# A hybrid convolution and attention step on eight cores: two diagonal-block buffers, an earlier first norm, residual places of their own, and value products as two column tiles

## The chip, the cores and the metric

The kernel runs on all 8 cores of one Trainium2 chip (two dies of four cores). All cores run the same program on their own share of the data. The metric is the time on the device of the slowest core, in microseconds; what is compared is the median of several runs. Profiles show one execution on its slowest core.

## The reference

Four layers, each x = x + gate * Mixer(modulated norm of x); then one last norm. Layers 0 and 2 use a convolution branch, layers 1 and 3 attention. The width is 1024, with 16 heads of 64. There are 16 prompts of 256 tokens, and 4 requests of 2048 tokens on a grid of 32 rows by 64 columns.

```python
def conv_branch(h, ...):
    a, b, z = split(h @ w_in, 3)
    u = depthwise_conv_31(a * sigmoid(b)) + dw_b
    u = silu(layer_norm(u)) * silu(z)
    return u @ w_out

def attention(h, ...):                       # latent tokens
    q, k, v, z = split(h @ w_in, 4)
    p = softmax([q k_window + bias, q k_ctx])  # 8 x 16 window, 512 cached keys
    out = p_window v_window + p_ctx v_ctx
    return (out * silu(z)) @ w_out

# each layer: shift, scale, gate = split(silu(c) @ ada_w + ada_b, 3)
#             x = x + gate * mixer(rms_norm(x) * (1 + scale) + shift)
```

Prompts go through the same layers, with full attention within a prompt; their keys and values are returned too.

## The kernel before

Each core takes half of one request's latent tokens, with a margin that shrinks from layer to layer, and two prompts. Tokens lie on the free axis and features on the partitions, in eight chunks of 128 features. Token tiles 0 to 3 are latent tokens, 4 and 5 the two prompts. One list of steps (`Rota.order`, line 226) is written out by hand; each engine's program walks the list and takes the steps that it has work for, so the order of the list is the order of each engine's queue. Semaphores carry all other dependences.

**Weights.** `with_loads` (line 157) places the weight loads in that list. There are four buffers `WB`, and load w stands behind the last step that uses weight w - 4. POOL issues them, and waits there until the buffer is free (line 905).

**Start.** SP loads three tiles of x, POOL the first weights. Four adaLN blocks (`ada_step`) are multiplied, then come the heads of the norms of tiles 0 and 1 (`norm_head`: squares on ACT, sums on TensorE at line 1048, the power on POOL at line 913), and the tail of tile 0 (`norm_tail`: the spread on TensorE at line 1057, scaling on VectorE at line 1503, shift on ACT at line 1302 into `HT`). At line 901 POOL waits for tile 2 of x before load 5.

**Convolution layer** (`conv_layer`, line 336). For each chunk n: two projections and their product (GLU, line 1068), a regrouping of the stream through DRAM by SP (`ub`, lines 859 and 831), the convolution as matmuls against diagonal blocks (line 1078), the way back through DRAM into `GC` (`ob`, lines 869 and 877), squares of the result on POOL (`lsq`, line 936) and their statistics on TensorE (`lst`, line 1092). The diagonal blocks of a chunk are built by POOL (`dg`, line 928) in one buffer `DG` from the taps `DWV`, two buffers that SP fills (line 852). Some adaLN blocks of later layers are multiplied behind each chunk. The gates z (line 1113) fill in for the GLU of the last two chunks. Then come normalisation, gates, and the output product with the residual (lines 1145 and 1572).

**Attention layer** (`na_layer`, line 482). For each chunk n (two heads): keys `kk` (line 1155), queries `q` and gates `s` (line 1166), and for an even n values `v` and `vp` of two chunks (lines 1177 and 1188). The list is made by `items` (line 444). Items of chunk n + 1 are slipped in between the units of chunk n. A unit is 64 queries of two heads: scores (lines 1200 and 1214 to 1216), maximum on VectorE (line 1598), exponential on ACT (line 1437), division (line 1609), a DMA transpose of the context part by SP (line 885), a transpose of the window part on TensorE (line 1224), the value product `V` on TensorE (lines 1239 to 1252) for a pair of units, and `E`, the evacuation times the gate on VectorE (lines 1621 and 1634). The value product multiplies the values of both heads with the probabilities of both heads and leaves half of the result unused. Prompt keys and values leave through two buffers `KO` (ACT line 1406, POOL lines 999 and 1008), which are free again when they have landed in the output. Before them in POOL's queue stand the copies of values into windows (`vwin`, line 991).

**End.** `out_na` (line 601) slips the output product of the attention layer in between the last units. Residual tiles go through three places `XT` (line 737) that ACT loads (line 819); a place is free again when its tile has been stored.

Of the kernel before, what the change touches and what calls it, by code (L numbers as in the profile page):

```python
# [156 lines left out]
def with_loads(steps, nw):  # L157
# [12 lines left out]
    later = []  # L170
    for k, s in enumerate(steps):
        while later and any(p["idx"] == s.get("w") for p in later):
            out.append(later.pop(0))
# [12 lines left out]
class Rota:  # L186
# [39 lines left out]
    def order(self):  # L226
# [217 lines left out]
    def items(self, i, n):  # L444
# [24 lines left out]
        for ti in range(len(Q_TILES[i])):  # L469
            out.append(dict(k="s", i=i, n=n, ti=ti, w=wb))  # L470
        out.append(dict(k="s", i=i, n=n, ti=-1, w=wb))
# [129 lines left out]
    def out_na(self, i, units, npair):  # L601
# [3 lines left out]
        tiles = [(4, 0), (5, 1), (0, 0), (1, 1), (2, 2), (3, 0)]  # L605
# [5 lines left out]
        for idx, (ti, xb) in enumerate(tiles):  # L611
# [9 lines left out]
            head, tail = [], []  # L621
            if prev is not None:
# [15 lines left out]
            if prev is not None and idx + 1 < len(tiles):  # L638
# [8 lines left out]
def build_program(known=None):  # L647
# [40 lines left out]
    with ExitStack() as st:  # L688
# [49 lines left out]

        VW, VP = [], []
# [26 lines left out]
        DGF = area(77312, 10240)  # L766
        DG = DGF.rearrange("p (g d m) -> p g d m", g=8, d=5)

# [38 lines left out]
        def load_tile(eng, waiter, s):  # L807
# [5 lines left out]
            if e == 0 or e == 2:  # L813
                if xb == 2:
# [6 lines left out]
        def sp_program(sync):  # L821
# [18 lines left out]
            for s in steps:  # L840
# [8 lines left out]
                elif k == "dg" and 1 <= s["n"] < NCH - 1:  # L849
                    i, m = s["i"], s["n"] + 1  # L850
                    sp.wait_ge(("dg", i, m - 2))
                    sync.dma_start(out=DWV[m % 2], in_=dwv_d[i // 2, m]).then_inc(*up16("dwv%d" % (m % 2), ("dwv", i, m)))
# [36 lines left out]
        def pool_program(pool):  # L889
            po = Waiter(pool, S)  # L890
            pool.dma_start(out=IDB[:], in_=ident_d).then_inc(*up16("idb", ("idb",)))
            for s in steps:
                k = s["k"]
                if k == "wload":
# [5 lines left out]
                    elif idx == NWB + 1:  # L900
                        po.wait_ge(("xl", -1, 2))
# [19 lines left out]
                elif k == "dg":  # L921
                    i, n = s["i"], s["n"]
                    po.wait_ge(("dwv", i, n), ("mk",))
                    if n == 0:
# [3 lines left out]
                    pool.tensor_tensor(out=DGF.rearrange("p (v m) -> p v m", m=16), in0=DWV[n % 2].unsqueeze(2).to_broadcast([128, 320, 16]),  # L928
# [85 lines left out]
        def pe_program(tensor):  # L1014
# [6 lines left out]
            for s in steps:  # L1021
# [49 lines left out]
                elif k == "conv":  # L1071
# [5 lines left out]
                    for q in range(5):  # L1077
                        mm = tensor.matmul(PS(bank[0])[:, 0:w - 4], lhsT=DG[:, g, q, :], rhs=u8[:, g, q:q + w - 4], start=(q == 0), stop=(q == 4))  # L1078
# [706 lines left out]
```

## Time and profile before

| | us |
|---|---|
| median of 3 runs | 2087.37 (2085.21 to 2103.17) |
| the profiled execution's own time | 2075.81 |
| its span on the slowest core (core 5) | 2074.2 |
| the eight cores' spans | 2042.9 to 2074.2 |

The page of the profile gives for that core: TensorE busy 80% of the span with 12,268 matmuls, VectorE 55% (2,320 instructions), ACT 47%, POOL 29%.

Layer 0 takes about the first 510 us, layer 1 the time to 1030, layer 2 to 1490, layer 3 the rest. Two things are to be kept in mind. Matmuls are pipelined and their ends are modelled, so the cost of one in a row of equal ones is the distance between starts and not its duration. And a wait for several things is put down to the one that came last.

### The profile page before, as it was taken

How to read it: one execution, taken by the hardware profiler on the slowest of the kernel's cores; microseconds unless marked ns; L12 is line 12 of the kernel's file. 1: busy time of each engine (PE TensorE's matmuls, PEld its weight loads, DVE VectorE, ACT ScalarE, POOL GpSimd, SP SyncE). 2: the span in 40 equal slices, each digit the busy share in tenths (PEclk: the TensorE clock that was granted, in tenths of full speed). 3: DMA queues.
4: the chain of work that ended last, by engine and by line, in shares of the span. 5: the costliest groups of instructions: out<-in, count | busy, mean ns of one | idle time of the engine just before them, and what ended most of it. 6: DMA issues, size and time to landing. Idle time of an engine off the chain costs nothing.

```text
span 2074.2 us, 39588 instructions; the slowest of 8 cores (2042.9 to 2074.2 us)
## 1 busy us (share of the span) xinstructions
PE 1665.5 (80%) x12268; PEld 1090.7 (53%) x12268; DVE 1138.0 (55%) x2320; ACT 968.6 (47%) x2072; POOL 606.8 (29%) x667
## 2 busy tenths in 40 slices
PE   1597978878789979798777989698868879888675
PEld 1454545556446555464555555466635546464454
DVE  0352223665377877777773324056536766768553
ACT  0531123444467766776563212145436656667321
POOL 1133664332514131141001355542251314140000
PEclk9998988987899999999898999789788989899866
DMA  8739774576465574767646588425446676764423
GB/s 154 186 95 177 174 145 128 138 141 135 105 100 103 97 121 82 108 111 94 131 126 149 126 171 179 101 85 139 119 88 95 101 105 100 113 102 77 115 82 102
DMA packets 330906, 248.98 MB, mean 120 GB/s; under 512 B 224976, under 2 KB 303056, under 8 KB 325584
## 3 DMA queue, kind: packets, MB, share of 16 engines
q0 software_dynamic: 35088, 95.22, 27.1%
q1 hardware_dynamic: 245696, 91.85, 23.5%
q10 hardware_dynamic: 49920, 59.38, 8.8%
q8 instruction: 107, 1.75, 0.4%
q14 instruction: 95, 0.78, 0.2%
HBM read 207.79 MB, written 54.59 MB: 126 GB/s over the span
## 4 chain that ended last, share of the span: by engine, by line
PE 44%; DMA 19%; issue 11%; DVE 11%; ACT 6%; POOL 5%; SPq 3%; DVEq 1%; ACTq 0%; POOLq 0%
DMA ARENA<-ARENA 7%; PE PS L1145 6%; PE PS L1068 5%; PE PS L1166 5%; PE PS L1155 3%; PE PS L1177 3%; PE PS L1113 2%; DMA WB<-ada_w 2%; PE PS L1078 2%; DMA ARENA<-xs 2%; DMA ARENA<-dwv 2%; PE PS L1048 2%; DVE ST L1598 2%; PE PS L1216 2%; PE PS L1057 2%
## 5 line engine op out<-in xcount | busy, mean ns | idle before, releaser
L1437 ACT ACTIVATE ARENA<-PS,ST 128x896 bf16<-128x896 f32 (+1 forms) x296 | 291.1, 984 | 180.5 <-DVE ST L1598 85.0
L1598 DVE TENSOR_REDUCE ST<-PS 128x1 f32<-128x896 f32 (+1 forms) x296 | 313.6, 1059 | 61.8 <-PE PS L1216 58.0
L1145 PE MATMUL PS<-GT,WB 128*128 128x256 bf16 (+3 forms) x1536 | 252.6, 323 | 31.5 <-DVE ARENA L1572 21.1
L1068 PE MATMUL PS<-HT,WB 128*128 128x400 bf16 (+3 forms) x1152 | 224.2, 356 | 2.8 <-ACT HT L1302 1.8
L1166 PE MATMUL PS<-HT,WB 128*128 128x512 bf16 (+1 forms) x896 | 202.6, 372 | 15.8 <-ACT SQ L1406 15.8
L1145 PEld LDWEIGHTS PS<-GT,WB 128*128 128x128 bf16 x1536 | 159.1, 108 | 105.5 <-issue 49.2
L991 POOL DMA_DIRECT2D ARENA<-GT x256 | 139.5, 564 | 197.4 <-ACT GT L1361 184.0
L1609 DVE TENSOR_SCALAR ARENA<-ARENA,ST 128x896 bf16<-128x896 bf16 (+2 forms) x424 | 160.7, 398 | 35.5 <-DVE ST L1604 0.5
L1214 PE MATMUL PS<-ARENA,IDB 128*128 128x384 bf16 (+1 forms) x296 | 99.2, 335 | 100.6 <-ACT ARENA L1437 52.9
L928 POOL TENSOR_TENSOR ARENA<-ARENA,MK 128x5120 bf16<-128x5120 f32 x16 | 142.3, 8894 | 128.7 <-DMA ARENA<-dwv 79.3
L1068 PEld LDWEIGHTS PS<-HT,WB 128*128 128x128 bf16 x1152 | 113.3, 100 | 104.9 <-issue 12.8
L1420 ACT ACTIVATE ARENA<-PS 128x384 bf16<-128x384 f32 (+1 forms) x296 | 137.1, 464 | 67.1 <-PE PS L1224 66.7
L1572 DVE SCALAR_TENSOR_TENSOR ARENA<-PS,GATE,ARENA 128x256 f32<-128x256 f32 (+3 forms) x192 | 123.8, 654 | 81.4 <-DMA ARENA<-xsd 47.8
L913 POOL TENSOR_TENSOR RS<-NV,NEGH 64x4 f32<-64x4 f32 (+4 forms) x30 | 30.5, 1017 | 437.5 <-DVE NV L1488 437.5
L1302 ACT ACTIVATE HT<-T,MODS 128x256 bf16<-128x256 f32 (+4 forms) x192 | 96.7, 560 | 105.1 <-DVE T L1503 105.0
L1166 PEld LDWEIGHTS PS<-HT,WB 128*128 128x128 bf16 x896 | 84.8, 99 | 91.2 <-issue 21.3
L1245 PE MATMUL PS<-ARENA 128*128 128x256 bf16 (+1 forms) x608 | 98.3, 288 | 41.6 <-DMA ARENA<-ARENA 33.1
L1113 PE MATMUL PS<-HT,WB 128*128 128x400 bf16 (+2 forms) x768 | 123.1, 319 | 5.9 <-DVE ARENA L1572 3.0
L1155 PE MATMUL PS<-HT,WB 128*128 128x400 bf16 (+2 forms) x640 | 126.0, 346 | 0.0
L1216 PE MATMUL PS<-ARENA 128*128 128x512 bf16 x296 | 122.3, 413 | 0.0
L1311 ACT ACTIVATE T<-PS 128x432 f32<-128x432 f32 (+3 forms) x72 | 38.4, 533 | 179.0 <-PE PS L1068 178.9
L1283 ACT ACTIVATE SQ<-ARENA 128x1024 bf16<-128x1024 f32 (+4 forms) x60 | 72.1, 1237 | 103.0 <-DMA ARENA<-xs 55.8
(113 smaller groups left out, 2824.6 us busy)
## 6 DMA issues: line engine op xcount, KB each, us to landing
WB<-ada_w POOLq DMA_DIRECT2D x18, 1024.0 KB, 11.3
ARENA<-GT POOLq DMA_DIRECT2D x176, 48.0 KB, 2.8
ARENA<-tm POOLq DMA_DIRECT2D x16, 480.0 KB, 5.9
ARENA<-xs SPq DMA_DIRECT2D x4, 1616.0 KB, 13.5
ARENA<-xs ACTq DMA_DIRECT2D x4, 1600.0 KB, 11.1
xsd<-ARENA ACTq DMA_DIRECT2D x4, 1600.0 KB, 8.5
WB<-cab POOLq DMA_DIRECT2D x6, 1024.0 KB, 10.9
ARENA<-ada_w POOLq DMA_DIRECT2D x24, 256.0 KB, 4.7
```

Of the source, the lines that this page charges most:

```text
L928: pool.tensor_tensor(out=DGF.rearrange("p (v m) -> p v m", m=16), in0=DWV[n % 2].unsqueeze(2).to_broadcast([128, 320, 16]), in1=MK[:].unsq ...
L991: pool.dma_start(out=VW[d % 2][32 * r:32 * r + 32, y, rb0:rb0 + m, :], in_=VN[p0:p0 + 32, at:at + 2 * m - 1:2, :]).then_inc(*up16("vwin%d" ...
L1068: mm = tensor.matmul(PS(bank[0])[:, :nt], lhsT=WB[w % NWB][:, c, col0:col0 + 128], rhs=HT[:, c, t0:t0 + nt], start=(c == 0), stop=(c == NC ...
L1113: mm = tensor.matmul(PS(bank[0])[:, :nt], lhsT=WB[w % NWB][:, c, (m % 4) * 128:(m % 4 + 1) * 128], rhs=HT[:, c, t0:t0 + nt], start=(c == 0 ...
L1145: mm = tensor.matmul(PS(bank[0])[:, :nt], lhsT=WB[w % NWB][:, n, (m % 4) * 128:(m % 4 + 1) * 128], rhs=rhs, start=(n == 0), stop=(n == NCH ...
L1155: mm = tensor.matmul(PS(bank[0])[:, :nt], lhsT=WB[w % NWB][:, c, (n % 2) * 128:(n % 2) * 128 + 128], rhs=HT[:, c, t0:t0 + nt], start=(c == ...
L1166: mm = tensor.matmul(PS(bank[0])[:, :nt], lhsT=WB[w % NWB][:, c, col0:col0 + 128], rhs=HT[:, c, t0:t0 + nt], start=(c == 0), stop=(c == NC ...
L1216: mm = tensor.matmul(ps[:, 0:512], lhsT=q, rhs=KC[n % 2], start=True, stop=True)
L1420: scalar.activation(out=PT[:, x["vs"] % 3, x["half"], 4:4 + m, :], in_=PS(bank[0])[:, 0:128 * m].rearrange("p (c m) -> p c m", m=128), fun ...
L1437: scalar.activation(out=P[u % 4][:, 0:x["nk"]], in_=ps[:, 0:x["nk"]], func=AF.Exp, bias=STT[u % 4][:, 0:1], scale=1.0, accum_out=STT[u % 4 ...
L1598: vector.reduce_max(out=STT[u % 4][:, 0:1], in_=ps[:, 0:x["nk"]], axis=AX.X, negate=True).then_inc(*up("max", ("max", u)))
L1609: vector.tensor_scalar(out=p, in0=p, scalar1=STT[u % 4][:, 8 + q:9 + q], scalar2=None, op0=ALU.mult).then_inc(*up("pn", *([("pn", u)] if q ...
```

## The change

- The head of the first tile's norm comes ahead of the four adaLN blocks. Loads 5 to 7 are held until the tail of that norm (a step `go`), and POOL no longer waits for tile 2 of x there.
- There are two buffers of diagonal blocks; the second lies where residual tile 1 lies in other stages. Block n + 2 is built behind convolution n. Its taps are loaded from ACT's queue, no longer from SP's. Squares of chunk n - 1 come ahead of convolution n. Three gate groups in place of five and four stand in the last two chunks. adaLN blocks are dealt out by rounding down.
- In the list of an attention chunk prompt keys come first, and prompt values stand on either side of the queries.
- In layer 3 four residual places lie in `HT`; their loads wait for the projections only.
- The value product is made for each head by itself: 64 stationary columns at column 0 or 64 of the array, 64 moving columns for each unit, both heads into the same columns of PSUM on the two halves of its partitions. One evacuation serves both heads.

```diff
@@ with_loads
     for k, s in enumerate(steps):
+        if s["k"] == "go":
+            out, held, gone = out + held, [], True
...
+            elif not gone and w > NWB:
+                held.append(dict(k="wload", idx=w, part=0, parts=1))
@@ order
+        yield from self.norm_head(-1, 0, 0)
         for _ in range(4):
             yield self.ada_step()
-        for ti in range(2):
-            yield from self.norm_head(-1, ti, ti)
+        yield from self.norm_head(-1, 1, 1)
@@ conv_layer
             yield from self.norm_tail(-1, 0, 0)
+            yield dict(k="go")
...
-        yield dict(k="dg", i=i, n=0, xu=self.xuser[2])
+        for n in range(2):
+            yield dict(k="dg", i=i, n=n, xu=self.xuser[2 - n])
...
-            if n >= 2:
-                yield dict(k="lsq", i=i, n=n - 2)
...
-                yield from itertools.islice(zs, 5 if n == 6 else 4)
+                yield from itertools.islice(zs, 3)
             if n >= 2:
                 yield dict(k="lst", i=i, n=n - 2, bsum=bsum, bsq=bsq)
-            if n == NCH - 1:
+            if n >= 1:
                 yield dict(k="lsq", i=i, n=n - 1)
             yield from self.conv(i, n)
-            if n + 1 < NCH:
-                yield dict(k="dg", i=i, n=n + 1, xu=None)
+            if n + 2 < NCH:
+                yield dict(k="dg", i=i, n=n + 2, xu=None)
             todo = [a for a in self.ada if a[0] <= i + 1]
-            for _ in range(-(-len(todo) // (6 - n)) if n < 6 else 0):
+            for _ in range(len(todo) // (6 - n) if n < 6 else 0):
                 yield self.ada_step()
-        yield from itertools.islice(zs, 3)
+        yield from itertools.islice(zs, 4)
@@ items
+        self.ko += 1
+        out.append(dict(k="kk", i=i, n=n, ti=-1, w=wa, ko=self.ko))
         for ti in range(len(K_TILES[i])):
             out.append(dict(k="kk", i=i, n=n, ti=ti, w=wa))
...
-        for ti in range(len(Q_TILES[i])):
-            out.append(dict(k="q", i=i, n=n, ti=ti, w=wb))
-        out.append(dict(k="q", i=i, n=n, ti=-1, w=wb))
-        self.ko += 1
-        out.append(dict(k="kk", i=i, n=n, ti=-1, w=wa, ko=self.ko))
-        if n % 2 == 0:
-            for h in range(2):
+        for h in range(2):
+            if n % 2 == 0:
                 self.ko += 1
                 out.append(dict(k="vp", i=i, n=n, h=h, w=wa, ko=self.ko))
...
+            if h == 0:
+                out += [dict(k="q", i=i, n=n, ti=ti, w=wb) for ti in list(range(len(Q_TILES[i]))) + [-1]]
@@ out_na
-        tiles = [(4, 0), (5, 1), (0, 0), (1, 1), (2, 2), (3, 0)]
+        tiles = [(4, 0), (5, 1)] + ([(0, 0), (1, 1), (2, 2), (3, 0)] if i == 1 else [(t, 3 + t) for t in range(4)])
...
+            if i == 3 and idx < 4:
+                yield dict(need=need, cost=0, steps=[self.xload(i, idx, 3 + idx, after=(("projdone", i),))])
@@ load_tile
-                if xb == 2:
+                if xb >= 1:
                     waiter.wait_ge(("convdone", e, 7))
@@ sp_program
-                elif k == "dg" and 1 <= s["n"] < NCH - 1:
-                    i, m = s["i"], s["n"] + 1
-                    sp.wait_ge(("dg", i, m - 2))
...
@@ pool_program
-                    elif idx == NWB + 1:
-                        po.wait_ge(("xl", -1, 2))
...
-                        po.wait_ge(("convdone", i, n - 1))
+                        po.wait_ge(("convdone", i, n - 2))
@@ pe_program, the value product of units (that of prompts likewise)
-                        lo = 128 * x["slot"]
+                        at = 64 * x["slot"]
                         for c in range(4):
-                            tensor.matmul(ps[:, lo:lo + 128 * len(xs)], lhsT=VC[n % 2][:, c, :], rhs=PT[:, v, 0:len(xs), c, :],
-                                          start=(c == 0), stop=False)
+                            for h in range(2):
+                                lo = 64 * h
+                                tensor.matmul(ps[lo:lo + 64, at:at + 64 * len(xs)], lhsT=VC[n % 2][:, c, lo:lo + 64],
+                                              rhs=PT[:, v, 0:len(xs), c, lo:lo + 64], start=(c == 0), stop=False,
+                                              tile_position=((0, lo) if lo else None))
...
@@ act_program
+                elif k == "dg" and s["n"] >= 2:
+                    i, m = s["i"], s["n"]
+                    ac.wait_ge(("dg", i, m - 2))
+                    scalar.dma_start(out=DWV[m % 2], in_=dwv_d[i // 2, m]).then_inc(*up16("dwvn%d" % (m % 2), ("dwv", i, m)))
@@ dve_program
+                    vector.tensor_tensor(out=g, in0=v, in1=g, op=ALU.mult).then_inc(*up("evac", key, ("bank", *bank)))
```

## Rows read from the trace of the kernel before

**Rows 1.** Busy time in stretches: us, then each engine busy (instructions), clock, DMA, GB/s

```profile
684.70:744.00 59.30, 47.78 (x344) 28.48 (x341) 48.43 (x100) 41.20 (x99) 7.22 (x13) 0.97 0.67 109
744.00:809.10 65.10, 59.62 (x477) 41.47 (x478) 48.37 (x99) 45.73 (x108) 23.26 (x41) 1.00 0.57 101
1930.00:2074.00 144.00, 96.64 (x778) 73.42 (x776) 65.22 (x151) 31.28 (x51) 6.04 (x6) 0.74 0.32 94
```

**Rows 2.** TensorE's waits, 120 to 340, then 1140 to 1350: total us, times, longest

```profile
PE PS L1092 <- POOL ARENA L936: 18.3, 4, 8.1
PE PS L1029 <- DMA WB<-ada_w: 11.5, 1, 11.5
PE PS L1092 <- POOL ARENA L936: 28.2, 5, 9.0
```

**Rows 3.** VectorE's waits from 1930; then the chain of waits: start, us, what

```profile
DVE ARENA L1572 <- DMA ARENA<-xsd: 30.3, 4, 10.5
...
1960.01 4.79 DMA yp<-ARENA
1964.86 5.44 DMA ARENA<-xsd
```

**Rows 4.** Instructions in order of time, near 60 us: start, us, engine, line

```profile
59.26 2.91 PE L1048 MATMUL PS<-ONE,SQ 128*101 128x1 bf16 x32 [10.72 <-ACT SQ L1283]
61.48 0.53 POOL L905 DMA_DIRECT2D WB<-cab  x1 [34.27 <-DMA ARENA<-xs]
64.38 2.00 PE L1057 MATMUL PS<-IDF,RS 101*128 101x101 f32 x8 [2.21 <-POOL RS L913]
```

**Rows 5.** Block builder, squares, the taps' load, three gate groups

```profile
L928 POOL TENSOR_TENSOR ARENA<-ARENA,MK x16: 8873/8894/8920, 129.4 to 1313.5; 128x5120 bf16<-128x5120 f32 x16
L936 POOL TENSOR_TENSOR ARENA<-GT 128x2160 bf16<-128x2160 bf16 x8 | 30.4, 3794 | 16.9 <-DMA GT<-od 14.6 <-PE PS L1092 2.2
DMA to landing us min/median/max: 2.3/10.2/20.6
316.92 4.22 PE L1113 MATMUL PS<-HT,WB 128*128 128x400 bf16 x24
```

**Rows 6.** Instructions in order of time, 156 to 181 us

```profile
156.24 0.59 POOL L905 DMA_DIRECT2D WB<-cab  x1
164.28 0.53 POOL L905 DMA_DIRECT2D WB<-ada_w  x1 [6.92 <-PE PS L1068]
180.63 0.99 PE L1029 MATMUL PS<-SCT,WB 128*128 128x2 bf16 x32 [11.48 <-DMA WB<-ada_w]
```

**Rows 7.** TensorE's waits at layer 3's start, 1500 to 1545

```profile
PE PS L1166 <- ACT SQ L1406: 11.0, 1, 11.0
```

**Rows 8.** Weight parts on POOL in order of time; the chain after them

```profile
1565.57 2.13 POOL L905 DMA_DIRECT2D WB<-nwa  x4
1571.45 2.28 POOL L905 DMA_DIRECT2D WB<-nwb  x4 [3.76 <-PE PS L1166]
...
1573.18 11.64 DMA ARENA<-ARENA
```

**Rows 9.** A value set of two units, in order of time

```profile
719.49 0.60 PE L1245 MATMUL PS<-ARENA 128*128 128x256 bf16 x4
719.93 0.50 PE L1252 MATMUL PS<-ARENA 128*128 128x128 bf16 x6
720.26 0.33 PE L1214 MATMUL PS<-ARENA,IDB 128*128 128x384 bf16 x1
```

**Rows 10.** Norm sums with 64 stationary columns between full ones, in order of time

```profile
102.73 1.18 PE L1068 MATMUL PS<-HT,WB 128*128 128x400 bf16 x6
103.84 1.17 PE L1048 MATMUL PS<-ONE,SQ 128*64 128x1 bf16 x32
104.95 0.51 PE L1068 MATMUL PS<-HT,WB 128*128 128x400 bf16 x2
```

**Rows 11.** Groups of instructions by line and form: busy us, mean ns

```profile
L1634 DVE TENSOR_TENSOR GT<-PS,GT 64x256 bf16<-64x256 f32 x144 | 60.4, 419 | 17.5 <-PE PS L1252 14.9 <-issue 0.3
```

More of the change, by code:

```diff
@@ L459, in items @@
                 out.append(dict(k="vwin", i=i, n=n, part=1))
-        for ti in range(len(Q_TILES[i])):
-            out.append(dict(k="q", i=i, n=n, ti=ti, w=wb))
-        out.append(dict(k="q", i=i, n=n, ti=-1, w=wb))
-        self.ko += 1
-        out.append(dict(k="kk", i=i, n=n, ti=-1, w=wa, ko=self.ko))
-        if n % 2 == 0:
-            for h in range(2):
+        for h in range(2):
+            if n % 2 == 0:
                 self.ko += 1
                 out.append(dict(k="vp", i=i, n=n, h=h, w=wa, ko=self.ko))
-        for ti in range(len(Q_TILES[i])):
-            out.append(dict(k="s", i=i, n=n, ti=ti, w=wb))
-        out.append(dict(k="s", i=i, n=n, ti=-1, w=wb))
+            if h == 0:
+                out += [dict(k="q", i=i, n=n, ti=ti, w=wb) for ti in list(range(len(Q_TILES[i]))) + [-1]]
+        out += [dict(k="s", i=i, n=n, ti=ti, w=wb) for ti in list(range(len(Q_TILES[i]))) + [-1]]
         return out
@@ L637, in out_na @@
                 yield dict(need=need, cost=1, steps=steps, ring=ring)
-            if prev is not None and idx + 1 < len(tiles):
+            if i == 1 and prev is not None and idx + 1 < len(tiles):
                 nti, nxb = tiles[idx + 1]
@@ L737, in build_program @@
         XT = [area(a, 12928).bitcast(F32).rearrange("p (c t) -> p c t", c=NCH) for a in (0, 16384, 76672)]
+        XT += [HT[:].rearrange("p c t -> p (c t)")[:, 4096 * k:4096 * k + 4096].bitcast(F32).rearrange("p (c t) -> p c t", c=NCH)
+               for k in range(4)]
         VW, VP = [], []
@@ L765, in build_program @@
         AQ = [area(a, 2048) for a in (12928, 29312)]
-        DGF = area(77312, 10240)
-        DG = DGF.rearrange("p (g d m) -> p g d m", g=8, d=5)
+        DGF = [area(a, 10240) for a in (77312, 16384)]
+        DG = [x.rearrange("p (g d m) -> p g d m", g=8, d=5) for x in DGF]
         def ht_keys(i, t0, n, c):
@@ L1077, in pe_program @@
                     for q in range(5):
-                        mm = tensor.matmul(PS(bank[0])[:, 0:w - 4], lhsT=DG[:, g, q, :], rhs=u8[:, g, q:q + w - 4], start=(q == 0), stop=(q == 4))
+                        mm = tensor.matmul(PS(bank[0])[:, 0:w - 4], lhsT=DG[n % 2][:, g, q, :], rhs=u8[:, g, q:q + w - 4], start=(q == 0), stop=(q == 4))
                     mm.then_inc(*up("conv", ("conv", i, n, g), ("convdone", i, n)))
@@ L1236, in pe_program @@
                         pe.wait_ge(("vp", i, d, x["p"]))
+                        rhs = PT[:, v, 0, :, :].rearrange("p (q k) m -> p q k m", k=2)
                         for kc in range(2):
-                            rhs = PT[:, v, 0, :, :].rearrange("p (q k) m -> p q k m", k=2)[:, :, kc, :]
-                            mm = tensor.matmul(ps, lhsT=VP[d % 2][:, 2 * x["p"] + kc, (n % 2) * 128:(n % 2) * 128 + 128], rhs=rhs,
-                                               start=(kc == 0), stop=(kc == 1))
+                            for h in range(2):
+                                lo = 64 * h
+                                vcol = (n % 2) * 128 + lo
+                                mm = tensor.matmul(ps[lo:lo + 64, 0:256], lhsT=VP[d % 2][:, 2 * x["p"] + kc, vcol:vcol + 64],
+                                                   rhs=rhs[:, :, kc, lo:lo + 64], start=(kc == 0), stop=(kc == 1),
+                                                   tile_position=((0, lo) if lo else None))
                     else:
                         pe.wait_ge(("vc", i, n), ("vwin", i, d, 0), ("vwin", i, d, 1))
-                        lo = 128 * x["slot"]
+                        at = 64 * x["slot"]
                         for c in range(4):
-                            tensor.matmul(ps[:, lo:lo + 128 * len(xs)], lhsT=VC[n % 2][:, c, :], rhs=PT[:, v, 0:len(xs), c, :],
-                                          start=(c == 0), stop=False)
+                            for h in range(2):
+                                lo = 64 * h
+                                tensor.matmul(ps[lo:lo + 64, at:at + 64 * len(xs)], lhsT=VC[n % 2][:, c, lo:lo + 64],
+                                              rhs=PT[:, v, 0:len(xs), c, lo:lo + 64], start=(c == 0), stop=False,
+                                              tile_position=((0, lo) if lo else None))
                         for y in xs:
-                            lo = 128 * y["slot"]
+                            at = 64 * y["slot"]
                             blocks = [0, 1] if y["b"] == 0 else [y["b"] - 1, y["b"], y["b"] + 1]
@@ L1251, in pe_program @@
                                 kp = 32 * min(4, V_ROWS[i] - 4 * rb)
-                                mm = tensor.matmul(ps[:, lo:lo + 128], lhsT=VW[d % 2][0:kp, y["cb"], rb, (n % 2) * 128:(n % 2) * 128 + 128],
-                                                   rhs=PT[0:kp, v, y["half"], 4 + lc, :], start=False, stop=(y is xs[-1] and lc == len(blocks) - 1))
+                                for h in range(2):
+                                    lo = 64 * h
+                                    vcol = (n % 2) * 128 + lo
+                                    mm = tensor.matmul(ps[lo:lo + 64, at:at + 64], lhsT=VW[d % 2][0:kp, y["cb"], rb, vcol:vcol + 64],
+                                                       rhs=PT[0:kp, v, y["half"], 4 + lc, lo:lo + 64], start=False,
+                                                       stop=(y is xs[-1] and lc == len(blocks) - 1),
+                                                       tile_position=((0, lo) if lo else None))
                     mm.then_inc(*up("value", *[("value", y["u"]) for y in xs], ("vset", x["vs"]), ("pairdone", i, n)))
```

30 lines of the change are left out of this document (10 added, 20 removed).

## Prediction

> **What bounds the kernel now.** I read the busy time of stages first (the view of stretches), then what ended TensorE's idle time in each stage, then the chain of work that ended last, and last single instructions in order of time. No engine bounds the whole span, so each stage is read by itself.
>
> In the attention layers one stretch is the time from one chunk's first prompt scores to the next. The stretches come in two kinds [rows 1]. In 744.0 to 809.1 TensorE is busy 59.6 of 65.1 us: the items of an even chunk (values, keys, queries, gates) are slipped in between units, and TensorE is the bound. In 684.7 to 744.0 it is busy 47.8 of 59.3 us: an odd chunk has fewer items, they run out, and the rest goes at the pace of a loop through scores, maximum, exponential and transpose. VectorE has 48.4 us of work in either, so it bounds neither. From 1930 to the end TensorE is busy 96.6 of 144 us at a granted clock of 0.74 [rows 1].
>
> In the convolution loops TensorE stands still for two reasons [rows 2]: for the squares of a chunk on POOL (18.3 us in layer 0, 28.2 in layer 2) and once for an adaLN weight block (11.5 us). At the end it stands still behind VectorE, which waits 30.3 us for residual tiles: a store of one tile, then the load of the next into the same place, 4.79 and 5.44 us one behind the other [rows 3].
>
> **First norm ahead.** Before, POOL reached the power for token tile 0 only after a weight load that it held back to 61.48, so the spread of the first norm started at 64.38 [rows 4]. After, that power comes ahead of the adaLN blocks. But the sums of tile 1 still stand in front of the spread on TensorE and end at 62.17 [rows 4]. So only 64.4 - 62.2 = 2.2 us can be gained; three weight loads now start after that point and run beside a tile load, which can take it back. I take 2 (0 to 4).
>
> **Two diagonal-block buffers.** A block takes POOL 8.89 us, squares 3.79 us [rows 5]. Before, one block per chunk starts after the convolution of the chunk ahead of it, and squares two chunks back are queued behind it on POOL; this is the wait of [rows 2]. After, block n + 2 is made after convolution n, and squares of chunk n - 1 stand ahead of convolution n, with a whole chunk of TensorE work to cover them. Their tap load moves from SP, where it came behind 16 other transfers of the chunk, to ACT; there it waits for a block that convolution n has already used, so nothing behind it on ACT is held, and its issue (half a microsecond, as for POOL's in [rows 4]) is hidden by the matmuls. But it is no longer a chunk early: it is started in the same slot as its block, and such a load took 2.3 to 20.6 us, 10.2 in the middle [rows 5]. With 10.2 the block ends 19 us after convolution n, and is needed only two chunks on: covered. Not covered is the end, where six gate matmul groups and one convolution stand between convolution 5 and the statistics of its squares: three groups took 4.2 us [rows 5], so with the convolution taken as one triple about 13 us, against 10.2 + 8.9 + 3.8 = 23. That leaves 10 us here and some 3 us at each of two neighbours. In layer 2 this is 28 - 16 = 12, plus matmuls that no longer run at the low clock behind each stall: 17 (10 to 24).
>
> In layer 0 the adaLN blocks are also dealt out by rounding down, so the last two stages carry two each. The last one's weight buffer comes free only with the last GLU of that stage, and two other blocks stand ahead of it in POOL's queue, which themselves wait for the diagonal block. It is the pattern that made the 11.5 us: three loads behind one another, the first issued at 156.2 and the third at 164.3, whose product starts at 180.6, 24 us after the first issue [rows 6]. There the diagonal block started at once; now it starts after a tap load of about 10 us, so I expect a wait of 11.5 + 10 = 21 us (13 with 2.3, 31 with 20.6), under which the late squares are hidden. The old 18.3 + 11.5 = 30 us become about 21, and low-clock matmuls behind three stalls are saved (some 2 us each): 15 (4 to 23).
>
> **Order of the projections.** At the start of layer 3 TensorE waits 11.0 us for an evacuation that itself waits for a cache write, because POOL issues 32 window copies (line 991) ahead of the prompt keys [rows 7]; layer 1 has the same with less. After, prompt keys go first and lie between the two halves of these copies, and prompt values are spread over the list. I take 9 of the 11 and 4 in layer 1: 13 (6 to 16). Also, weights of keys and values come free five items earlier in an odd chunk. Before, both weight bursts were issued within 8 us (1565.6 and 1571.5) and a transpose took 11.64 us from 1573.2 [rows 8]; apart they hurt less. There are six such stretches: 6 (0 to 18).
>
> **Value products as two column tiles.** Six 128-column products take 0.33 us and a set of two units 0.77 us, so a 128-column product costs 0.055 us and hides its weight load [rows 9]. After, such a set has 8 products of 128 and 12 of 64 moving columns, with 64 stationary columns. The only rows with 64 stationary columns are the norm sums: 32 of them in 1.17 us, some 0.032 us for each load and product [rows 10]. That form has edges: the matmuls ahead go at 0.168 us each (six in 1.18, two in 0.51), so the next could start at 103.74 and starts at 103.84; behind, 32 steps end at 104.87 and the next starts at 104.95: 0.10 + 0.08 us [rows 10]. The Trainium skill, TensorEngine Tiling (Array Packing), section Tiling Modes, has the reason: a change of tiling mode, not of tile, drains the engine. By that rule each set pays both edges, as I count; were it a change of tile only, the sum would be 25 us lower.
>
> If the load sets the pace: 20 x 0.032 + 0.18 = 0.82, 0.05 us more than now. If nothing overlaps between tiles: 8 x 0.055 + 12 x 0.032 + 0.18 = 1.00, 0.23 more. If pairs run side by side: 4 x 0.055 + 6 x 0.032 + 0.18 = 0.59, 0.18 less. Nearest is the first; I take 0.10, since its row has one tile alone. By the code there are 13 sets a chunk in layer 1 and 10 in layer 3, 184 in all; three quarters fall where TensorE bounds: 184 x 0.75 x 0.10 = 14 us lost (32 lost to 25 gained). The evacuations become one of 128 partitions in place of two of 64: 112 fewer, each 0.42 us [rows 11], 47 us of VectorE. It bounds neither kind of stretch, so most is worth nothing; a step off the loop where TensorE idles: 5 (0 to 12). Net 9 lost.
>
> **Own residual places.** In layer 3 the four sample tiles get places in the normed input, dead once the last projection is done; nothing is left for their loads to wait for. Two store-load pairs of 10.2 us and one more load alone, about 26 us by [rows 3], go; tile 2 may also start before the last unit, and TensorE, no longer stopped for 10 us at a time, should keep the high clock: 30 (20 to 42). The same edit makes the second residual load of the even layers wait for the convolutions, as the third did already: nothing, as ACT reaches it behind gate work that follows them.
>
> **Sum.** 2 + 17 + 15 + 13 + 6 - 9 + 30 = 74 us. Against the profiled execution's 2075.8 that is 2002; the median of the runs lies 11.6 us above that execution, so I say 2013.
>
> **Rivals.**
> (a) The forecast, 1985 to 2040: 0.56.
> (b) The convolution stalls only change their name (tap load and adaLN block in place of squares): the 32 us go, 2045. For it: a tap load of 20.6 us has happened [rows 5]. Against: blocks are a chunk ahead. 0.17.
> (c) The tiles run side by side, so the set costs 0.59: the 14 us lost become 25 won, 1974. The Trainium skill, same page and section, says that tiles load and multiply in parallel. By the traces: the load alone goes at 0.032, half the pace that this needs in pairs. 0.14.
> (d) Little moves: the stalls stay as in (b), products cost 0.23 us more (18 us further), and the end gains its lower bound: about 2073, within 1%. 0.08.
> (e) Slower than before: the two edges of a set cost far more than at the norm sums. The other terms give 88, so it decides from 88 / (184 x 0.75) = 0.64 us a set, against 0.18 seen; at 0.8 it is 2110. For it: sets stand alone between full-array work, 184 times. Against: a drain lasts as long as a matmul's tail, seen both ways. 0.05.
>
> **Numbers.** The range 1970 to 2060 takes in (a), (b) and half of (c), and leaves out 0.2. One per cent, 21 us, is about what a measurement of this kernel can tell from no change. Faster by more than that (below 2066): 0.87; within: 0.08; slower: 0.05.
>
> **What would show it.** The wait for squares should fall below 10 us in each even layer, and a wait for an adaLN block of about 20 us should stand near the end of layer 0's loop. A set of two units should take 0.8 to 0.9 us against 0.77, and product evacuations should be 112. VectorE's wait for residual tiles at the end should be near zero, and the stretch from the last chunk's prompt scores should shorten by about 30 us. The start should be 2 us earlier, no more. I am wrong if TensorE's busy time in even-chunk stretches moves by more than 3 us, if the granted clock in attention falls by a tenth, or if the end is bound by its own matmuls so that the loads were cover.

## The result and the profile after

The changed kernel takes 2011.7 us (median of 4 runs, 2001.7 to 2022.0) against 2087.4 us (median of 3) of the kernel before beside it; the ratio of the means is 0.9617, 95% interval 0.953 to 0.970. The profiled execution took 2007.2 us, its slowest core (core 6) spans 2005.3 us, and the mean over the eight cores went from 2057.0 to 1992.1 us. Medians and ratios are of fast runs, those within 1.5% of the fastest of their kernel and without a die that lags at a lower granted clock; a_first below shows lower clocks on cores 4 to 7 of its profiled execution, so its stages are compared on cores 0 to 3.

I cut both profiled executions at the same instructions and took the mean over eight cores, so that one core's luck drops out: starts of the first spread of the first norm, of the first projection behind the last spread of that norm (in layer 2: of the first projection; the table calls both the first conv chunk), of line 1102 (the turn of a layer's statistics, behind its loop), and of the first prompt scores of the first and the last chunk. This table is worked out from the records; us, "gain" is before minus after:

```
stage                                    before   after   gain   forecast
to the spread of the first norm            63.1    61.4    1.6    2
from there to the first conv chunk         55.5    60.9   -5.4    0
layer 0: chunks, loop, to statistics      212.1   203.0    9.1   15
to the first scores of layer 1            218.7   213.0    5.7    4
layer 1: seven stretches of chunks        437.7   450.3  -12.6   } -3 (bursts 6,
layer 3: seven stretches of chunks        376.1   370.9    5.2   }  products -9)
out of layer 1, into layer 2              136.0   134.9    1.0    0
layer 2: chunks, loop, to statistics      210.6   192.1   18.5   17
to the first scores of layer 3            188.0   176.6   11.4    9
last chunk and end                        159.2   129.0   30.3   30
sum                                      2057.0  1992.1   64.9   74
```

The waits that answer to [rows 2] come first: TensorE's waits by releaser on core 6, from 110 to 340 and from 1170 to 1330 us (total us, times, longest).

```profile
PE PS L1029 <- DMA WB<-ada_w: 23.5, 1, 23.5
PE PS L1068 <- ACT HT L1314: 2.2, 1, 2.2
...
PE PS L1078 <- ACT ARENA L1333: 6.3, 1, 6.3
PE PS L1092 <- POOL ARENA L936: 2.5, 1, 2.5
```

On this core the wait for squares is gone from layer 0 and 2.5 us in layer 2 (0.4 and 6.0 us on the mean over the cores); one long wait for an adaLN block stands in layer 0. Next the end, VectorE's waits from 1875 us on, against [rows 3]:

```profile
DVE NV L1504 <- PE PS L1048: 14.0, 6, 4.9
DVE HT L1588 <- PE PS L1145: 13.1, 16, 1.6
DVE ARENA L1588 <- PE PS L1145: 7.9, 7, 3.3
```

No wait for a residual tile is left. Next the attention layers, where the table shows the surprise: a stretch with the items of an odd chunk and one with those of an even chunk, in layer 1 on core 6 (columns as in [rows 1]).

```profile
672.00:742.70 70.70, 50.69 (x443) 28.21 (x448) 44.57 (x92) 41.92 (x99) 7.22 (x13) 0.86 0.67 92
742.70:806.90 64.20, 58.61 (x576) 38.69 (x586) 44.58 (x91) 45.90 (x108) 23.23 (x41) 0.97 0.58 102
```

TensorE's waits in layer 1, from 520 to 1005 us:

```profile
PE PS L1214 <- ACT ARENA L1453: 32.9, 37, 2.9
PE PS L1251 <- DMA ARENA<-ARENA: 24.8, 9, 5.8
```

And the product evacuations, by line, against [rows 11] (busy us, mean ns; idle before and its releasers):

```profile
L1643 DVE TENSOR_TENSOR GT<-PS,GT 128x256 bf16<-128x256 f32 x112 | 44.9, 401 | 14.5 <-PE PS L1262 9.5 <-PE PS L1242 4.4
```

Evacuations are 112, as counted, and VectorE is busy 44.6 us in a stretch in place of 48.4 [rows 1]. But the odd stretch is 70.7 us long (66.1 on the mean over the cores, 61.7 before), and value products wait 24.8 us for transposes. Last, two value sets of two units in layer 3, instructions in order of time, against [rows 9]:

```profile
1705.58 0.41 PE L1251 MATMUL PS<-ARENA 128*64 128x128 bf16 x8
1705.83 0.35 PE L1262 MATMUL PS<-ARENA 128*64 128x64 bf16 x12
1706.11 0.34 PE L1214 MATMUL PS<-ARENA,IDB 128*128 128x384 bf16 x1
...
1711.55 0.41 PE L1251 MATMUL PS<-ARENA 128*64 128x128 bf16 x8
1711.79 0.35 PE L1262 MATMUL PS<-ARENA 128*64 128x64 bf16 x12
1712.08 0.34 PE L1214 MATMUL PS<-ARENA,IDB 128*128 128x384 bf16 x1
```

From the first product to the next matmul it is 0.53 us, against 0.77.

### The profile page after: what moved, and what is told of

Its sections match the earlier page's. It is cut to its first block, busy times and chain, and to the rows that moved or that the text cites. A ratio compares the mean times of both kernels' runs of the same rounds, so it can differ in the third digit from the quotient of the medians.

```text
span 2005.3 us, 42324 instructions; the slowest of 8 cores (1980.1 to 2005.3 us)
## 1 busy us (share of the span) xinstructions
PE 1601.0 (80%) x13626; PEld 1030.4 (51%) x13764; DVE 1065.6 (53%) x2208; ACT 968.5 (48%) x2072; POOL 607.0 (30%) x667
## 3 DMA queue, kind: packets, MB, share of 16 engines
q0 software_dynamic: 35088, 95.22, 29.2%
## 4 chain that ended last, share of the span: by engine, by line
PE 50%; DMA 20%; issue 9%; DVE 9%; ACT 7%; POOL 3%; SPq 1%; ACTq 1%; DVEq 0%; another core or an unknown queue 0%; POOLq 0%
DMA ARENA<-ARENA 11%; PE PS L1068 10%; PE PS L1145 7%; PE PS L1113 5%; PE PS L1166 4%; PE PS L1155 4%; PE PS L1177 3%; PE PS L1078 3%; DMA WB<-ada_w 3%; DMA ARENA<-xs 2%; DVE ST L1614 2%; PE PS L1048 2%; PE PS L1214 2%; PE PS L1057 2%; ACT SQ L1295 2%
## 5 line engine op out<-in xcount | busy, mean ns | idle before, releaser
L1145 PE MATMUL PS<-GT,WB 128*128 128x256 bf16 (+3 forms) x1536 | 247.3, 319 | 30.0 <-DVE ARENA L1588 16.5
L1436 ACT ACTIVATE ARENA<-PS 128x384 bf16<-128x384 f32 (+1 forms) x296 | 137.3, 465 | 60.5 <-PE PS L1224 60.1
L1588 DVE SCALAR_TENSOR_TENSOR ARENA<-PS,GATE,ARENA 128x256 f32<-128x256 f32 (+3 forms) x160 | 109.2, 689 | 50.6 <-PE PS L1145 30.3
L1533 DVE TENSOR_TENSOR ARENA<-PS,T 128x400 bf16<-128x400 f32 (+2 forms) x56 | 50.6, 903 | 129.6 <-ACT T L1323 129.6
L1620 DVE RECIPROCAL ST<-ST 128x1 f32<-128x1 f32 (+1 forms) x328 | 51.8, 158 | 121.3 <-ACT ARENA L1453 111.3
L1519 DVE SCALAR_TENSOR_TENSOR T<-ARENA,AMOD,PS 128x256 f32<-128x256 f32 (+4 forms) x192 | 95.0, 548 | 38.8 <-PE PS L1057 35.2
## 6 DMA issues: line engine op xcount, KB each, us to landing
WB<-cab POOLq DMA_DIRECT2D x6, 1024.0 KB, 10.9
```

The lines of the kernel that those rows point to most:

```text
L1145: mm = tensor.matmul(PS(bank[0])[:, :nt], lhsT=WB[w % NWB][:, n, (m % 4) * 128:(m % 4 + 1) * 128], rhs=rhs, start=(n == 0), stop=(n == NCH ...
L1436: scalar.activation(out=PT[:, x["vs"] % 3, x["half"], 4:4 + m, :], in_=PS(bank[0])[:, 0:128 * m].rearrange("p (c m) -> p c m", m=128), fun ...
```

## The experiments

Names beginning with b are the kernel before with one part of the change, names beginning with a the changed kernel with one part undone or altered. Stage times are means over the cores, as in the table. The kernel before beside them took 2080.4 to 2085.7 us.

**Products or projection order: which part costs layer 1 its 12.6 us?** Four kernels, each with one of the two parts. b_tiles takes the value branch and its evacuation over, a_notiles takes them back; b_order takes the function `items` over, a_oldorder takes it back.

```
 b_tiles / a_notiles: the change of lines 1234 to 1268 (matmuls) and 1630 to 1643 (evacuation), alone / undone
-  tensor.matmul(ps[:, lo:lo + 128 * len(xs)], lhsT=VC[n % 2][:, c, :], ...)
+  for h in range(2):
+      tensor.matmul(ps[lo:lo + 64, at:at + 64 * len(xs)], lhsT=VC[n % 2][:, c, lo:lo + 64], ..., tile_position=...)
 b_order / a_oldorder: the change of items(), alone / undone
-  v, k0..k3, q, q(prompt), k(prompt), vp0, vp1, s, s(prompt)
+  v, k(prompt), k0..k3, vp0, q, q(prompt), vp1, s, s(prompt)
```

> The kernel before with the value products as two column tiles and one evacuation, nothing else. In the changed kernel a two-unit set lasts 0.53 us to the next product against 0.85 before, 152 such sets, while the eight chunks of layer 1 together became 12.6 us longer and those of layer 3 5.2 us shorter (means over the cores). Theory T (the tiles bring nothing themselves: what they save comes back as a lower granted clock and as waiting for the softmax loop): within 8 us of the kernel before, with a clock in layer 1 lower by about 0.05 than before. Theory O (the tiles bring their 152 x 0.32 us where TensorE bounds, some 34 us, and the new order of the projections gives it back): about 2060 us, 30 us faster than before.

> The kernel before with the new order of the projections alone. Theory T: the waits at the start of both attention layers go (some 13 us) and the chunks stay as they are: 13 us faster. Theory O: the start gains 13 but the chunks lose 30 to 40 through weight loads that come earlier and beside transposes: about 20 us slower.

> The changed kernel with the value products and their evacuation as before. Theory T: within 8 us of the changed kernel (2012). Theory O: some 34 us slower than the changed kernel, about 2045. My sum as it stood (tiles lose 9): about 2003.

> The changed kernel with the old order of the projections. Theory T: the waits at the two starts come back, about 13 us slower than the changed kernel, 2025. Theory O: the starts lose 13, the chunks gain 30 to 40: about 1990.

Measured: b_tiles 2065.2 us, ratio 0.992 (0.989 to 0.995); b_order 2079.2, 0.998 (0.995 to 1.002); a_notiles 2034.0, 0.973 (0.966 to 0.980); a_oldorder 2004.4, 0.963 (0.959 to 0.967). Neither theory holds alone. The products bring 10 to 23 us by b_tiles, less than theory O had and on the other side of zero from my sum. The order brings nothing by itself, and its stages say why:

```
gain of one part, us              start L1  chunks L1  start L3  chunks L3
order  (before -> b_order)            6.9      -13.6     11.3       1.5
order  (a_oldorder -> after)          6.7      -13.3     10.2      -6.3
tiles  (before -> b_tiles)           -0.9        1.0      0.1       5.8
tiles  (a_notiles -> after)          -0.9        1.3      1.5       7.2
```

The starts gain 17 to 18 us and the chunks give 12 to 20 of them back. Stretch by stretch, after minus a_oldorder is 2.5, 1.2, 2.8, 1.3, 4.7, -0.6, 1.4 in layer 1: of 13.3 us, 11.4 fall in the four stretches whose items are those of an odd chunk. There only two things differ: prompt keys go first, and the weights of keys and values come free earlier. The other pair is less clear: from before to b_order 7.1 of 13.6 us fall in these stretches, the rest in those of even chunks.

**What in the order costs the chunks.** a_first keeps the new order for the first chunk alone. a_latew keeps prompt keys first everywhere, and moves one key projection of odd chunks behind the queries, which frees the weights where the old order did.

```
 a_first
+  def items(self, i, n):
+      return self.items_new(i, n) if n == 0 else self.items_old(i, n)
 a_latew
-  for ti in range(len(K_TILES[i])):
+  for ti in range(len(K_TILES[i]) - n % 2):
 ...
+  if n % 2:
+      out.append(dict(k="kk", i=i, n=n, ti=len(K_TILES[i]) - 1, w=wa))
   out += [dict(k="s", ...
```

> The changed kernel with the new order of the projections in the first chunk of each attention layer only, and the old order in the seven others. By the runs so far the new order gains 7 and 11 us at the two starts and loses 13 us in layer 1's chunks and up to 6 in layer 3's (means over the cores). If the two are separate, both starts stay short and the chunks are as with the old order: some 15 us faster than the changed kernel, ratio to before near 0.953. If the loss comes from the starts themselves (what is made early there is in the way later): as the changed kernel.

> The changed kernel with one key projection of each odd chunk moved behind its query projections, so that the weights of keys and values come free four items later, as in the old order; prompt keys stay first. Theory W (the earlier weight load is the cause: it follows the context loads at once, one long stretch of copies in which transposes stand still): layer 1's odd stretches, which lost 11 us together, get most of it back; about 10 us faster than the changed kernel. Theory K (prompt keys ahead of the others are the cause): the chunks stay as in the changed kernel.

Measured: a_first 2001.3 us, 0.960 (0.954 to 0.965); a_latew 1996.0, 0.958 (0.953 to 0.963). By stages a_first shortens layer 1's chunks by 12.5 us and leaves layer 3's as they are; a_latew shortens them by 15.3 and 8.8, and the odd stretches of layer 1 from 64.0, 66.1, 65.8, 62.6 to 60.9, 60.1, 60.8, 61.6. Prompt keys still go first there, so theory K falls and W stands. By whole times alone neither kernel can be told from the changed one, as the intervals overlap; but a_best and a_best2 below hold the same edit, and their stages repeat it: 13.2 and 12.0 us in layer 1, 7.5 and 8.4 in layer 3. The cause is seen in POOL's instructions in order of time; first the changed kernel, then a_latew, both on core 6:

```profile
687.02 0.55 POOL L974 DMA_DIRECT2D ARENA<-tm  x1 [2.72 <-PE PS L1262]
...
691.41 2.12 POOL L905 DMA_DIRECT2D WB<-nwa  x4 [2.76 <-PE PS L1155]
722.65 2.27 POOL L905 DMA_DIRECT2D WB<-nwb  x4 [29.12 <-PE PS L1166]
```

```profile
684.93 0.55 POOL L976 DMA_DIRECT2D ARENA<-tm  x1 [2.56 <-PE PS L1264]
...
700.42 2.13 POOL L907 DMA_DIRECT2D WB<-nwa  x4 [13.86 <-PE PS L1157]
710.66 2.12 POOL L907 DMA_DIRECT2D WB<-nwb  x4 [8.12 <-PE PS L1168]
```

In the changed kernel the first weights come 4.4 us behind the context tables, in a_latew 15.5 us. What that does to transposes is in the view of DMA queues, changed kernel: 690 to 694, then 706 to 712 us (q0 is POOL's queue, q1 the one of the transposes; packets, MB, share of 16 engines; and median us to landing).

```profile
q0 software_dynamic: 230, 0.57, 91.2%
q1 hardware_dynamic: 39, 0.00, 1.4%
ARENA<-ARENA SPq DMA_TRANSPOSE x2, 15.7
...
q1 hardware_dynamic: 1592, 0.38, 36.0%
ARENA<-ARENA SPq DMA_TRANSPOSE x2, 2.4
```

In the first stretch transposes nearly stand still: 39 packets in 4 us, 32 of them of 4 bytes, where they move 1592 in 6 us alone. By their sizes the 230 packets of the copies are still of tables alone (3840 and 1024 bytes; weights have 2048), and beside its tables a_latew stops the transposes too (687 to 691 us: 74 packets against 266). The difference lies behind the tables. In a_latew transposes then run nearly alone (2024 packets in the 3 us from 692); in the changed kernel the weights follow at once, and transposes move 1544 packets in the 11 us from 694. Those issued from 690 to 694 land after 15.7 us, those from 706 to 712 after 2.4. In a_latew, where tables, key weights and query weights are three stretches (684 to 700, to 710.5, to 724 us), the medians are 4.2, 6.9 and 3.4 us, and the wait of value products for transposes in layer 1 on core 6 falls from the 24.8 us above:

```profile
PE PS L1253 <- DMA ARENA<-ARENA: 11.8, 8, 2.7
```

Over the cores this wait is 21.7 us in layer 1's chunks of the changed kernel, 12.3 in a_latew and 11.4 in a_oldorder, so it is 10.3 of the 13.3 us that the order costs there. In layer 3 it is 17.1, 4.3 and 18.8 us: there the order did not lengthen it, a_latew shortens it, and what the order's 6.3 us are stays open. With the old products the order lengthens it in layer 1 only from 7.8 to 11.9 us (before and b_order), while TensorE's busy time rises by 5.0 us at a granted clock of 0.942 in place of 0.955; what makes up the rest of those 13.6 us stays open. The Trainium skill, DMA: Bandwidth & Descriptors, section Queues, rings and completion order, says that each engine takes whole packets, of several descriptors each, from its queues in turn. The trace counts pieces of 4 to 3840 bytes, so 39 against 230 neither bears this out nor refutes it. Why the transposes move so few beside the tables stays open.

**The wait for an adaLN block in layer 0.** a_ceil deals the blocks out as before; a_best has a_latew's edit, and each tap load one chunk earlier.

```
 a_ceil
-  for _ in range(len(todo) // (6 - n) if n < 6 else 0):
+  for _ in range(-(-len(todo) // (6 - n)) if n < 6 else 0):
 a_best (beside a_latew's edit), on ScalarE's queue
-  ac.wait_ge(("dg", i, m - 2)); scalar.dma_start(out=DWV[m % 2], ...)        # at block m
+  for m in ((2, 3) if s["n"] == 2 else (s["n"] + 1,)): the same, if m < NCH  # at block m - 1
```

> The changed kernel with the adaLN blocks of the even layers dealt out by rounding up, as before. If the wait of 22 to 24 us at the end of layer 0's loop comes from two blocks that the rounding leaves to the last stages, it goes, and a wait of about 10 us as in the kernel before [rows 2] stands at an earlier stage: layer 0's loop 12 us shorter. If it is only the slower weight loads, the same wait of some 20 us stands earlier: no change.

> The changed kernel with weights of keys and values freed late in odd chunks, and each tap load issued one chunk earlier on ScalarE's queue. From the first edit some 20 us (as measured alone). From the second: in the changed kernel POOL waits 6.4 us for taps just ahead of the adaLN load issued at 260.2 us, which lands 25 us later beside two output-gate weight loads. If the tap is what delays it, as I forecast (11.5 + 10), the wait of 22 us falls by 6 to 10. If it is the three loads side by side, it falls by 2 at most, as all three start earlier together.

Measured: a_ceil 2017.9 us, 0.968 (0.962 to 0.973), and layer 0's loop 10.4 us longer: the wait stays (20.8 us, mean over the cores, against 20.1) but stands earlier, and 4.4 us of waits for squares and their input are back. Neither expectation had that. The loop is then 213.4 us, against 212.1 in the kernel before: in layer 0 two block buffers alone bring nothing, and the gain there hangs on rounding down. a_best 1996.5 us, 0.959 (0.954 to 0.963), no faster than a_latew: the wait is 20.5 us against 19.5, the loop 3.4 us longer. So the taps alone are not the cause. The cause shows on core 7 of the changed kernel, which ran differently. POOL's instructions in order of time, changed kernel, core 6 and then core 7:

```profile
250.25 8.90 POOL L928 TENSOR_TENSOR ARENA<-ARENA,MK 128x5120 bf16<-128x5120 f32 x1 [6.43 <-DMA ARENA<-dwv]
259.09 1.12 POOL L905 DMA_DIRECT2D WB<-cz  x2
260.20 0.55 POOL L905 DMA_DIRECT2D WB<-ada_w  x1
...
250.36 1.12 POOL L905 DMA_DIRECT2D WB<-cz  x2
260.76 0.53 POOL L905 DMA_DIRECT2D WB<-ada_w  x1 [9.28 <-PE PS L1068]
```

The landing of that load (KB, us), from the view of DMA issues, 240 to 292 us, again core 6 and then core 7:

```profile
WB<-ada_w POOLq DMA_DIRECT2D x1, 1024.0 KB, 25.1
...
WB<-ada_w POOLq DMA_DIRECT2D x1, 1024.0 KB, 13.3
```

And a_best on core 6, POOL in order of time:

```profile
253.17 1.12 POOL L907 DMA_DIRECT2D WB<-cz  x2
254.28 0.55 POOL L907 DMA_DIRECT2D WB<-ada_w  x1
```

In a_best POOL no longer waits for taps there, and the load still takes 23.1 us. In the changed kernel on core 6 it is issued 1.1 us behind two output-gate weight loads and takes 25.1; on core 7, 10.4 us behind them, it takes 13.3, and the wait there is 6.7 us. The cores of b_conv (below) part in the same way: four issue it 9.4 to 10.2 us behind (13.6 to 15.3 us to landing, waits of 7.0 to 8.7), four 1.1 to 1.6 us behind (22.1 to 25.8, waits of 15.1 to 22.4). Three loads of 1 MB side by side make the wait. But a shorter wait is not a shorter loop: core 7's loop takes 201.9 us, the mean is 203.0, as waits of 5.5 us for VectorE and 4.8 us for an evacuation stand there instead. Why a_best's loop is 3.4 us longer stays open.

**The head.** a_oldhead takes the head back; a_best2 is a_best with the old head.

```
-  yield from self.norm_head(-1, 0, 0)
   for _ in range(4):
       yield self.ada_step()
-  yield from self.norm_head(-1, 1, 1)
+  for ti in range(2):
+      yield from self.norm_head(-1, ti, ti)
 ... and in with_loads() and POOL's program: weight loads no longer held for the first norm
```

> The changed kernel with its head as before: both norm heads behind the adaLN blocks, weight loads not held. The changed head starts the first norm 1.6 us earlier but reaches the first convolution chunk 3.8 us later (means over the cores). If that is from the held weight loads, which run beside the fourth token tile's load: this kernel reaches it about 4 us earlier. But the layer's loop may give it back, if its long wait for an adaLN block ends when the weights land: then no change by the end of the loop.

> The same with the old head (both norm heads behind the adaLN blocks, weight loads not held). Alone, the old head reached the first convolution chunk 2.2 us earlier and the end of layer 0's loop 1.4 us earlier. If the two simply add: 1 to 2 us faster than without it, within what can be measured.

Measured: a_oldhead 2011.6 us (two runs, 2010.4 and 2012.8), 0.965 (0.960 to 0.970), which can't be told from the changed kernel; a_best2 1989.5 us, 0.956 (0.951 to 0.960), the best ratio here, though its interval covers a_best's. By stages both agree: the first spread is 2.7 and 3.2 us later with the old head, the first convolution chunk 2.2 and 1.4 us earlier. ScalarE's and POOL's instructions on core 6 show how, changed kernel, then before:

```profile
64.03 0.59 POOL L905 DMA_DIRECT2D WB<-cab  x1
64.62 1.07 POOL L905 DMA_DIRECT2D WB<-ada_w  x2
...
95.12 2.99 ACT L1295 ACTIVATE SQ<-ARENA 128x1616 bf16<-128x1616 f32 x2 [13.33 <-DMA ARENA<-xs]
```

```profile
59.69 0.53 POOL L905 DMA_DIRECT2D WB<-cab  x1 [35.29 <-DMA ARENA<-xs]
60.22 1.07 POOL L905 DMA_DIRECT2D WB<-ada_w  x2
...
86.97 2.99 ACT L1283 ACTIVATE SQ<-ARENA 128x1616 bf16<-128x1616 f32 x2 [5.61 <-DMA ARENA<-xs]
```

The three weight loads start 4.4 us later, the fourth token tile's load is issued at nearly the same time (69.1 and 69.3 us) but takes 25.9 us to land in place of 17.6, and its squares start 8.2 us later.

**The two parts that seemed safe, alone.** b_res takes the residual places over, b_conv the convolution loops.

```
 b_res
-  tiles = [(4, 0), (5, 1), (0, 0), (1, 1), (2, 2), (3, 0)]
+  tiles = [(4, 0), (5, 1)] + ([(0, 0), ...] if i == 1 else [(t, 3 + t) for t in range(4)])
+  XT += [HT ... [:, 4096 * k:4096 * k + 4096] ... for k in range(4)]
 b_conv
-  DGF = area(77312, 10240)
+  DGF = [area(a, 10240) for a in (77312, 16384)]
 ... with the slots of dg, lsq and the adaLN blocks and the tap loads of the changed kernel
```

> The kernel before with own residual places for the four sample tiles of layer 3, nothing else. My step: the two store-load pairs and one more load go from the end, 30 us (20 to 42), and all of it behind the last chunk; the rest stays. Rival (the end is bound by its own matmuls and the loads were cover): under 10 us.

> The kernel before with the convolution loops of the changed one (two diagonal-block buffers, tap loads on ScalarE's queue, squares a chunk behind, adaLN blocks dealt out by rounding down), nothing else. My steps: layer 0 gains 15, layer 2 gains 17, 32 us in all. By the stages of the changed kernel (-9 and -18): 27 us. Rival (the stalls only change their name): about the time of the kernel before.

Measured: b_res 2055.1 us, 0.989 (0.982 to 0.995); its last chunk and end take 130.1 us against 159.2, all of its gain (the other stages together are 11.6 us longer, each by 3 us at most), and VectorE's longest wait there is again for TensorE. b_conv 2053.0 us, 0.987 (0.982 to 0.992): layer 0's loop gains 9.7 us, layer 2's 20.5.

## Why the time came out where it was forecast

The forecast was 2013 us and the median is 2012, but four of its steps missed, and the two largest cancelled, which is luck. So is the last part of the agreement: the stages gained 64.9 us and not 74. The forecast added 11.6 us to reach the median from one execution; the medians lie 75.7 us apart (2087.4 to 2011.7), the slowest cores of the two profiled executions 68.9.

- **Own residual places:** 30 forecast, 29.2 alone and 30.3 in the change. VectorE's waits for transfers there, 30.5 us over the cores, are gone, and the granted clock went from 0.76 to 0.83. The step held as written.
- **Layer 2's blocks:** 17 forecast; 18.5 and 20.5. Over the cores the squares' wait fell from 27.9 to 6.0 us, not to 16 (10.9 with the waits of the same matmuls for a transfer): my count of what covers the last squares was too careful, and other waits (6.3 us for an evacuation above) took part of what that leaves. The 5 us for the low clock had no row: TensorE's busy time fell by 3.1 us, and its granted clock rose from 0.927 to 0.958.
- **Layer 0's blocks:** 15 forecast; 9.1 and 9.7. Two faults. The old waits of [rows 2] are core 5's, 29.8 us; over eight cores they are 25.6. And the new wait of 21 us came (20.1), but not from "11.5 + 10": the step that put a tap load of 10 us in front of it failed. It is a load of 1 MB behind two others. The 6 us for the low clock had no row either: TensorE's busy time fell by 4.1 us.
- **First norm:** the spread came 1.6 us earlier, 2 forecast, but the next stage lost 5.4. I had said that weight loads beside a tile load could take the 2 us back; they took more, and the range of 0 to 4 should have reached below zero.
- **Order of the projections:** the starts gained 17 us where I took 13. The step "apart they hurt less", 6 us, failed: I saw two bursts 6 us apart in [rows 8], and not the third, the context tables, behind which the earlier one moved. The chunks became 12 to 20 us longer; a_latew shows that the earlier load did it in the changed kernel.
- **Value products:** "the load sets the pace", 0.10 us a set lost, failed; rival (c) had the mechanism. A set's 8 products of 128 and 12 of 64 columns start within 0.41 us (medians over the sets of core 6), near the 4 x 0.055 + 6 x 0.03 = 0.40 that pairs side by side give. The edges were sized right: the first product starts 0.26 us behind the matmul ahead, before 0.17, and the next matmul 0.13 us behind the last product, before 0.06: 0.16 us in all. So a set costs 0.53 + 0.09 = 0.62 us against 0.77. The Trainium skill, TensorEngine Tiling (Array Packing), section Tiling Modes, says both things, that a change of mode drains the engine and that tiles load and multiply in parallel; the edges and the 0.41 us agree with both.
- **But rival (c)'s gain of 25 us did not come either.** Of the 184 sets 112 are as above and save 0.15 us each, 32 of two units at the edge of the grid (8 products of 64 columns in place of 12) save 0.10, 8 of one unit 0.04, and the 32 prompt sets nothing (0.43 before, 0.34 + 0.09 after): 20 us of TensorE. Its busy time in the chunks fell by 16.5 us in b_tiles (374.6 to 367.3 and 309.7 to 300.5), and the chunks by 6.8. The granted clock in those stretches, mean over the cores, fell from 0.955 to 0.932 in layer 1 and from 0.911 to 0.897 in layer 3, which fits that the other matmuls take longer (in layer 1 the starts of a projection's 400-column matmuls lie 191 ns apart on the mean, 189 before); and what the stretches have beside TensorE's busy time rose from 63.1 to 69.4 and from 66.4 to 69.8 us: the loop waited instead. From a_notiles to the changed kernel the clock falls too in layer 1 (0.948 to 0.928), but not in layer 3 (0.920 to 0.921). That the shorter products are what lowers it was not tried apart from them, nor were the evacuations, half in number, so what these gave is not known.

## What to carry to other kernels

When a projection or a load is moved, list every copy that already runs in that stretch, not only its partner: two copies that a loop bears when they lie apart can hold it up when they touch. A step that frees weights earlier costs where it starts their load beside something that a loop waits for; here moving one projection back gave, by stages, what the whole reordering had lost. And cut both traces into the same stages, over all cores, before believing that a sum came out right: here one step was 16 us too low and another 18 to 26 too high.

## What I had not expected of the hardware

- Beside copies of tables, transposes moved 39 packets in 4 us while the copies moved 230; those issued then, with weight loads right behind the tables, landed after 15.7 us, and after 2.4 with no copy beside them.
- One load of 1 MB lands in 13.3 us when issued 10.4 us behind two others, in 25.1 us when issued 1.1 us behind them; on the core with the short landing the loop was 1.1 us shorter than on the mean.
- 20 products of 64 stationary columns, in pairs of column tiles, start within 0.41 us; 10 of 128 columns with the same work started within 0.72 us.
- With shorter value products the granted clock went down in layer 1's chunks, from 0.955 to 0.932 alone and from 0.948 to 0.928 in the change; in layer 3 it did so in one of the two pairs only.
